# RMS-norm statistics kept one token to a partition, and matmuls on constants added to the two-map attention of a two-block transformer kernel

## What was changed

Sums of squares: the squared chunk becomes the stationary operand, 128 tokens at a time, with two columns of ones moving. PO then has one token to a partition and two equal columns for each group of 128 tokens. The root and the reciprocal work on W/128 columns (`rcol`). A new function, `spread`, brings the reciprocals to all partitions: for each 128 tokens one matmul with the column, repeated 128 times, as stationary operand and the identity as moving one, into PO, from which `xr` reads them. PO is held until the norm's last `xr`, and what writes PO next waits for that.

Attention: `keep_busy` puts matmuls of the matrix of ones with 256 columns of constants into the auxiliary bank that the step's transposes will overwrite, ahead of the wait for the combined map: four in each of the first two "c" steps, one in each of the others.

```diff
@@ -330,7 +330,7 @@
 
 
 SEMAPHORES = ["small", "x_in", "hi", "lo", "raw_used", "unit", "pm_act", "pm_dve", "aux", "aux_act", "aux_dve",
-              "silu_c", "mod", "sq", "sumsq", "sd", "rinv", "xr", "hhi", "hlo", "xres",
+              "silu_c", "mod", "sq", "sumsq", "sd", "rinv", "rspread", "xr", "hhi", "hlo", "xres",
               "zsq", "zss", "zsd", "z", "ztr", "vcopy", "gel", "avn", "mixm", "othi", "otlo",
               "negm", "p", "pt_act", "pt_dve", "ptr", "pv", "snk", "snkx", "o", "ocs", "ocss", "ocsd", "ocn",
               "cv1", "cvd", "silu", "prod", "ghi", "glo", "lg", "lx", "lxd", "lr", "la", "lm", "ls", "lh", "ly", "zn", "adap", "score", "sadd", "cstdma", "rowsdma", "mixdma", "biasdma", "cmb",
@@ -398,6 +398,7 @@
         silr = sb("silr", 256)
         sel = sb("sel", 2)
         maskb = sb("maskb", 192)
+        rcol = sb("rcol", 8)
         nsink = sb("nsink", 16)
         assert cursor[0] <= 229344, cursor[0]
 
@@ -484,7 +485,11 @@
             return T[:, a:a + W]
 
         def rinv_of(n, W):
-            return tslot(2) if W == 512 else X[:, 7 * 512 + 256:8 * 512]
+            return PO[:, 0:W]
+
+        def last_piece(n):
+
+            return (n, 2 * KD - 1 if n in (0, 2) else KD - 1)
 
         def moving(u):
 
@@ -861,7 +866,8 @@
             def root(n, W):
 
                 act.wait_ge(*at("sumsq", (n, 7)))
-                act.activation(rinv_of(n, W), PO[:, 0:W], ACT.Sqrt, scale=1.0 / D, bias=eps[:, 0:1]).then_inc(*tick("sd", n))
+                act.activation(rcol[:, 0:W // 128], view(PO[:, 0:W // 64], "p (t z) -> p t z", z=2)[:, :, 0], ACT.Sqrt,
+                               scale=1.0 / D, bias=eps[:, 0:1]).then_inc(*tick("sd", n))
 
             root(0, 512)
             act.wait_ge(*at("prep", "lam"))
@@ -1363,7 +1369,7 @@
             arow_copy(0)
             arow_copy(1)
             dve.wait_ge(*at("sd", 0))
-            dve.reciprocal(rinv_of(0, 512), rinv_of(0, 512)).then_inc(*tick("rinv", (0, 0)))
+            dve.reciprocal(rcol[:, 4:8], rcol[:, 0:4]).then_inc(*tick("rinv", 0))
             ada_first_done(0)
             arow_copy(2)
             ada_first_done(1)
@@ -1382,13 +1388,10 @@
                     for s in range(len(pieces) + 1):
                         if s < len(pieces):
                             k, whos = pieces[s]
-                            part = whos if len(pieces) > KD else [0]
-                            if n not in (0, 7) and k == 0:
-                                q = slice(part[0] * 256, part[0] * 256 + 256) if len(pieces) > KD else slice(0, W)
-                                dve.reciprocal(r[:, q], r[:, q]).then_inc(*tick("rinv", (n, part[0])))
-                            if k == 0:
-                                dve.wait_ge(*at("rinv", (n if n != 7 else 6, part[0] if n else 0)))
+                            if n not in (0, 7) and s == 0:
+                                dve.reciprocal(rcol[:, 4:4 + W // 128], rcol[:, 0:W // 128]).then_inc(*tick("rinv", n))
                             if s == 0:
+                                dve.wait_ge(*at("rspread", n if n != 7 else 6))
                                 dve.wait_ge(*at("mod", v + 1))
 
                             if s >= 3:
@@ -1678,9 +1681,22 @@
                         g = attention_steps(st)[-1]["grp"]
                         pe.wait_ge(*at("pm_dve", ("PO", st, g)))
                     elif n:
-                        pe.wait_ge(*at("sd", n - 1 if n != 8 else 6))
+                        pe.wait_ge(*at("xr", last_piece(n - 1)))
                 pe.wait_ge(*at("sq", (n, k)))
-                pe.matmul(PO[:, 0:W], ones, sqslot(k, W), start=(k == 0), stop=(k == 7)).then_inc(*tick("sumsq", (n, k)))
+                nt = W // 128
+                for t in range(nt):
+                    ins = pe.matmul(PO[:, 2 * t:2 * t + 2], sqslot(k, W)[:, t * 128:t * 128 + 128], ones[:, 0:2],
+                                    start=(k == 0 and t == 0), stop=(k == 7 and t == nt - 1))
+                ins.then_inc(*tick("sumsq", (n, k)))
+
+            def spread(n, W):
+
+
+                pe.wait_ge(*at("rinv", n))
+                for t in range(W // 128):
+                    ins = pe.matmul(PO[:, t * 128:t * 128 + 128], rcol[:, 4 + t:5 + t].to_broadcast([P, 128]), ident,
+                                    start=(t == 0), stop=(t == W // 128 - 1))
+                ins.then_inc(*tick("rspread", n))
 
             def mix(st):
 
@@ -1695,6 +1711,12 @@
                             ins = pe.matmul(dst[:, t * 256:t * 256 + 256], vt[:, tt * 640 + j * 128:tt * 640 + j * 128 + 128],
                                             wsT[:, j * 256:j * 256 + 256], start=True, stop=True)
                         ins.then_inc(*tick("aux", key))
+
+            def keep_busy(dst, m):
+
+
+                for _ in range(4 if m < 2 else 1):
+                    pe.matmul(dst[:, 0:256], ones, cst[:, 0:256], start=True, stop=True)
 
             def attn(st):
                 steps = attention_steps(st)
@@ -1738,13 +1760,17 @@
                     if 0 <= m < len(steps):
                         x = steps[m]
                         k, nc_ = x["kind"], x["nk"] // 128
+                        if k == "c":
+                            dst = take(("T", st, m, 0))
+                            keep_busy(dst, m)
                         pe.wait_ge(*at("cmb" if k == "c" else "p", (st, m)))
                         pieces = [Ps[m % 2][:, (e * 512 if k != "m" else e * x["nk"]) + c * 128:(e * 512 if k != "m" else e * x["nk"]) + c * 128 + 128]
                                   for e in range(len(x["slots"])) for c in range(nc_)]
                         per = len(pieces) // t_banks(x)
                         for b in range(t_banks(x)):
                             key = ("T", st, m, b)
-                            dst = take(key)
+                            if k != "c":
+                                dst = take(key)
                             for c in range(per):
                                 ins = pe.transpose(dst[:, c * 128:c * 128 + 128], pieces[b * per + c], ident)
                             ins.then_inc(*tick("aux", key))
@@ -1753,7 +1779,7 @@
                         x = steps[m]
                         if x["slots"][0] == 0:
                             if m == 0:
-                                pe.wait_ge(*at("sd", {"L0": 0, "L1": 2, "M1": 6}[st]))
+                                pe.wait_ge(*at("xr", last_piece({"L0": 0, "L1": 2, "M1": 7}[st])))
                             else:
                                 pe.wait_ge(*at("pm_dve", ("PO", st, steps[m - 1]["grp"])))
                         for b in range(t_banks(x)):
@@ -1821,6 +1847,7 @@
             direct_part(1, 0)
             sumsq(0, 7, 512)
             direct_part(1, 1)
+            spread(0, 512)
             direct_columns(0)
             direct_part(2, 0)
             direct_part(2, 1)
@@ -1835,6 +1862,8 @@
                     for a in late:
                         sumsq(*a)
                     late = []
+                if step[0] == "norm" and step[1] not in (0, 7):
+                    spread(step[1], step[3])
                 if step[0] == "attn":
                     last = UNITS[first_of("out", step[1]) - 1]
                     if is_qk(last):
```

## What the kernel has to compute

```python
def rms_norm(x, gain=None):
    xf = x.astype(jnp.float32)
    y = xf * lax.rsqrt(jnp.mean(xf * xf, axis=-1, keepdims=True) + EPS)
    ...
def modulate(h, shift, scale):
    return h * (1 + scale) + shift

def diff_attn_block(q, k, v, lam):          # 4 heads, two maps each, 32 wide
    s = jnp.einsum('bqhmd,bkhmd->bhmqk', q, k).astype(jnp.float32) * q.shape[-1] ** -0.5
    p = jax.nn.softmax(s, axis=-1)
    pd = p[:, :, 0] - lam * p[:, :, 1]
    return jnp.einsum('bhqk,bkhd->bqhd', pd.astype(v.dtype), v)
```

## Where the time went without the edit

| | |
|---|---|
| time, median of 3 runs | 1857.04 us (1854.72 to 1859.99) |
| the profiled execution | 1859.22 us, span 1857.4 us |
| mean granted TensorE clock | 0.938 of full |
| busy: PE, DVE, ACT | 1715.1 us (92%), 1318.6 us (71%), 825.9 us (44%) |
| chain that ended last | PE 77%, DVE 13%, ACT 4%, issue 2%, DMA 2% |
| all square-sum matmuls (L1683) | 128 records, 48 of 512 columns and 80 of 256 |
| reciprocals of the norms (L1388) | 5 of 128x256 on X, 3 more on T (2 of 128x256, 1 of 128x512) |

### Profiler output for the unedited kernel

The page is one execution under the profiler, slowest core; times in us unless marked ns, Lnnn a source line. Parts: engine busy times, 40 slices in busy tenths (PEclk is TensorE's granted clock), DMA queues, the critical chain, the costliest instruction groups (busy, mean ns, idle before and its releaser), DMA issues.

```text
span 1857.4 us, 28006 instructions
## 1 busy us (share of the span) xinstructions
PE 1715.1 (92%) x11486; PEld 1523.4 (82%) x11486; DVE 1318.6 (71%) x1849; ACT 825.9 (44%) x1185; POOL 150.2 (8%) x155
## 2 busy tenths in 40 slices
PE   5998989899999998889899998957999989889999
PEld 2886677688788876876899997957999979689999
DVE  4676667788888877645577877889888886755453
ACT  3333452543224423535464545483635444436362
POOL 0313000011001100430010000010000000000000
PEclk8998599999999999887999998988999989799999
DMA  9531003243464455310246656636798974124552
GB/s 375 183 133 72 1 1 124 94 165 111 173 244 189 160 202 201 114 69 1 91 145 219 231 178 239 232 118 257 284 350 335 344 272 163 68 91 162 197 169 86
DMA packets 46574, 317.81 MB, mean 171 GB/s; under 512 B 5232, under 2 KB 6256, under 8 KB 12272
## 3 DMA queue, kind: packets, MB, share of 16 engines
q1 hardware_dynamic: 45936, 312.68, 46.5%
q0 software_dynamic: 512, 3.35, 0.5%
HBM read 314.96 MB, written 1.05 MB: 170 GB/s over the span
## 4 chain that ended last, share of the span: by engine, by line
PE 77%; DVE 13%; ACT 4%; issue 2%; DMA 2%; POOL 2%; POOLq 0%; DVEq 0%; SPq 0%; ACTq 0%
PE PM L1497 20%; PE PM L1499 20%; PE PM L1498 20%; PE PO L1765 4%; PE PM L1729 4%; DVE wlo L938 3%; PE PX L1749 2%; DVE acc L967 2%; ACT whi L651 1%; PE PO L1683 1%; PE PX L1662 1%; DVE Hlo L1408 1%; PE PM L1571 1%; DVE T L1398 1%; PE PM L1572 1%
## 5 line engine op out<-in xcount | busy, mean ns | idle before, releaser
L1497 PE MATMUL PM<-Hhi,whi 128*128 128x256 f32 (+1 forms) x1686 | 527.6, 313 | 22.8 <-DVE Hlo L1343 17.4
L938 DVE TENSOR_TENSOR wlo<-raw,whi 128x2048 fp32r<-128x2048 f32 (+3 forms) x204 | 444.4, 2178 | 136.1 <-ACT whi L651 135.6
L1499 PE MATMUL PM<-Hhi,wlo 128*128 128x256 f32 (+1 forms) x1686 | 522.3, 310 | 0.0
L1498 PE MATMUL PM<-Hlo,whi 128*128 128x256 f32 (+1 forms) x1686 | 522.3, 310 | 0.0
L651 ACT ACTIVATE whi<-raw 128x2048 fp32r<-128x2048 f32 (+3 forms) x204 | 365.2, 1790 | 135.5 <-PE PM L1499 83.5
L1497 PEld LDWEIGHTS PM<-Hhi,whi 128*128 128x128 f32 x1686 | 322.8, 191 | 52.0 <-issue 28.2
L1498 PEld LDWEIGHTS PM<-Hlo,whi 128*128 128x128 f32 x1686 | 323.0, 192 | 16.3 <-issue 0.2
L1499 PEld LDWEIGHTS PM<-Hhi,wlo 128*128 128x128 f32 x1686 | 322.8, 191 | 16.5
L1497 PE MATMUL PM<-Ghi,whi 128*128 128x256 f32 (+1 forms) x864 | 267.6, 310 | 0.8 <-DVE X L1113 0.8
L1499 PE MATMUL PM<-Ghi,wlo 128*128 128x256 f32 (+1 forms) x864 | 263.3, 305 | 0.0
L1498 PE MATMUL PM<-Glo,whi 128*128 128x256 f32 (+1 forms) x864 | 263.2, 305 | 0.0
(11 more groups left out here) (210 smaller groups left out, 2287.9 us busy)
## 6 DMA issues: line engine op xcount, KB each, us to landing
raw<-in_ada SPq DMA_DIRECT2D x104, 1024.0 KB, 5.3
raw<-in_wm SPq DMA_DIRECT2D x93, 1024.0 KB, 5.1
raw<-in_wl SPq DMA_DIRECT2D x68, 1024.0 KB, 5.3
raw<-in_wl SPq DMA_DIRECT2D x32, 704.0 KB, 4.1
raw<-in_wm SPq DMA_DIRECT2D x5, 768.0 KB, 4.5
raw<-in_wm SPq DMA_DIRECT2D x4, 704.0 KB, 4.0
X<-in_x SPq DMA_DIRECT2D x1, 2048.0 KB, 11.9
bias<-in_bias POOLq DMA_DIRECT2D x1, 2048.0 KB, 10.5
```

The source lines that it names most:

```text
L938: dve.tensor_tensor(wslot(wlo, i, usize(u)), slot_raw(n, usize(u)), wslot(whi, i, usize(u)).bitcast(F32), ALU.subtract)\
L1497: pe.matmul(out, st_hi, mv_hi, start=first, stop=False)
L1498: pe.matmul(out, st_hi, mv_lo, start=False, stop=False)
L1499: return pe.matmul(out, st_lo, mv_hi, start=False, stop=last)
```

## Forecast, written ahead of the run

TensorE was taken to stand still at norm boundaries and to bound the attention's "c" steps at half clock. Norms -11 us and attention -16 us sum to -27 us: 1830 us, range 1812 to 1852.

## Timing with the edit

New time over old: 0.9953, so close to no change.

The changed kernel takes 1846.74 us (median of 8 runs, 1842.04 to 1850.94) against 1855.01 us for the kernel before, measured beside it (8 runs, 1853.04 to 1859.99): ratio 0.9953, 95% interval 0.9936 to 0.9969. That is 8 us faster where 27 us were forecast. The profiled execution took 1850.94 us, span 1849.1 us, mean granted clock 0.955 (before 0.938).

The account below looks back on a forecast made before the run.

Parts of the forecast that it names:

- Attention, forecast -16 us: Two-map attention's "c" steps: added matmuls lift TensorE's half clock; -27 us, bursts cost 14 us, first "b" steps -3 us.
- the groups: First two "c" steps of each attention: the two bursts of added matmuls, at half clock, cost 14 us.
- the other gains: Attention: 12 long steps at 1.8 us and 8 short at 0.7 us give -27 us; first "b" steps -3 us.
- Start, forecast 0 us: Norm 0, at the kernel's start: waits for weights and gives nothing.
- cost about the same either way: Norms' sums of squares: narrow or wide, about the same cost, so no gain or loss.
- norm 0 waits for weights: Kernel's start: the reason given for norm 0 giving nothing.
- Later norms, forecast -11 us: Norm boundaries: five of 256 tokens give about 1.2 us each, norm 1 2.5 us, norm 2 2.7 us.
- The first mis-sized term: Norm boundaries: the spread's two or four narrow fp32 matmuls take 0.5 to 1.0 us with the hand-over.
- The second term: Norm boundaries: wait for VectorE ahead of the reciprocal; the forecast gave it no time.
- The way to the other side: Attention: clock stays at 0.50, 36 added matmuls add 30 to 40 us, about 1880 us; slower had chance 0.15.

## Review

### Why the prediction was half right

**In sum.** The forecast was -27 us and the kernel became 8.3 us faster. In the two traces the start is 12.3 us slower where the forecast had no change, everything outside the start and the attention gives 3.6 us where the norms were to give 11 us, and the attention gives 17.0 us where 16 us were expected. The measured 1846.74 us lies within the stated 1812 to 1852 us only because the range was wide: two of the three terms were far off, in the same direction.

**Attention, forecast -16 us: right in mechanism, and the size came out, partly by luck.** The argument was that the "c" steps are bound by a TensorE at half clock and that fuller matmuls would lift it. With only the attention's matmuls added to the kernel before, the time fell from 1855.86 to 1839.15 us, and in the whole change's trace the two attentions are 10.9 and 6.1 us shorter. A long step takes 2.96 us in place of 4.66 us (forecast: 1.8 us less, measured 1.7). The full clock came after the first group of four added matmuls, not after both: the second group ran at full clock already, so the groups took 10.5 us in the two attentions together (3.6 and 1.8 us in L0, 3.3 and 1.8 us in L1) where the forecast had 14 us, and the other gains came out about 2.5 us smaller than forecast. In the kernel before, TensorE had been busy without a gap from 175 to 225 us at a granted clock of 0.50 (1.2 GHz). What it did in that stretch was mostly scores over 32 of the 128 rows, transposes of 128 columns and products of 64 columns. With four 128x128 matmuls of 256 columns in each of the first two steps and one in each later step it ran at 2.4 GHz.

The Trainium skill, "TensorE: Matmul & The Clock Gate", Part 1, says that the throttled state is the default and that activity releases it. The trace agrees (from 0.50 to 1.00 after the first four added matmuls), with the addition that here the absence of idle time was not enough.

**Start, forecast 0 us, with sums that "cost about the same either way": wrong, and the main cause of the small gain.** Norm 0's first scaled piece came 10.8 us later, at 53.2 us instead of 42.4 us (with the norms' change alone, whose start is the same code, at 49.5 us). With norm 0 alone put back into its old form the changed kernel took 1837.44 us instead of 1846.74 us. The forecast priced the narrow sums by their own durations, and at the same clock that was right: eight records of two columns take 1.05 us at full clock, two of 512 columns 1.10 us. It left out the clock of everything around them. In the kernel before, the first sums of 512 columns over the full array were running when the clock rose, at 17.7 us; with two moving columns it stayed at 1.2 GHz until 43.8 us, and the untouched products of the modulation took 1.93 us each instead of 1.06 us. The last of the first four ended at 36.0 us and not at 27.7 us: 8.3 of the 10.8 us.

That the clock does it, and not the number or order of the matmuls, was shown by putting fourteen wide matmuls of no use into the idle time ahead of the sums. The first three sums and the next product then ran at full clock (2.79 and 1.07 us), and from the first sum to the end of the fourth product it was 18.1 us in place of 21.5 us, although the clock fell at 18.0 us, as the fourth sum began. An estimate from these durations: with the full clock throughout, the same eight sums and four products would take 8 x 0.93 + 4 x 1.07 = 11.7 us, less than the 13.3 us of the kernel before, whose first sums ran at half clock. So the larger number of narrow matmuls is not what cost the time. The remaining 2.5 us of the 10.8 us are not taken apart by any run. TensorE waits 0.90 us for the reciprocal and spends 2.07 us on the spread, in its order ahead of the remaining modulation. With the spread moved back the first piece came at 50.4 us, but without moving it 49.5 us was measured too. The loads wait for the buffers that the products free: the next load after the first six is issued at the end of the third product, at 32.4 us and no longer at 25.7 us, and the first slice of the page moves 285 GB/s and no longer 375.

The start was dismissed with "norm 0 waits for weights". It does so only at its end, and the waits for loads (about 4 us of the kernel before) are no buffer against a TensorE that is slower for 20 us and issues the loads late.

**Later norms, forecast -11 us: right in direction, too large.** Root and reciprocal came out at 0.43 us together (forecast 0.35 us). The first mis-sized term is the spread, 0.5 to 1.0 us in the forecast. It runs after the narrow sums or an idle moment, and in norms 1 to 5 at half clock: 1.22 us for 256 tokens and 2.08 us for 512. In norms 6 and 8 it took 0.71 us. From the root's start to the first piece:

| norm | before, us | after, us |
|---|---|---|
| 1 | 4.11 | 2.64 |
| 2 | 2.51 | 3.10 |
| 3 | 2.29 | 1.77 |
| 4 | 3.11 | 2.48 |
| 5 | 3.18 | 3.09 |
| 6 | 3.71 | 2.98 |
| 8 | 2.30 | 1.26 |
| sum | 21.2 | 17.3 |

Norm 2 also lost its second reciprocal of 1.75 us, so the gross gain is 5.6 us; after changes elsewhere 3.6 us are left. In norm 8 the spread ran at full clock, and there the gain is 1.03 us, close to the forecast 1.2 us.

The second term was put at nothing: the wait for VectorE itself. The forecast took its chain from norms 1 and 3, where the reciprocal follows the root at once. In norms 2, 4, 5 and 6 of the changed kernel VectorE, whose instructions run in order, is still at the modulation when the root is done. Norm 5 of the changed kernel, in the timeline:

```profile
1286.21 0.26 ACT L869 ACTIVATE rcol<-PO,eps 128x2 f32<-128x2 f32 x1 [1.10 <-PE PO L1688]
...
1287.82 0.16 DVE L1392 RECIPROCAL rcol<-rcol 128x2 f32<-128x2 f32 x1
1288.03 1.22 PE L1697 MATMUL PO<-cst,rcol 128*128 128x128 f32 x4 [1.86 <-DVE rcol L1392]
```

The reciprocal begins 1.35 us after the root's end (0.94 us before the change), so the shorter root gave nothing there, and norm 5 gained 0.1 us. In norm 6 that wait is 1.76 us, and with the spread at full clock the gain is still only 0.7 us. The norms' change by itself, with the attention left alone, makes the kernel slower: 1864.10 us against 1856.94 us, ratio 1.0037 (1.0022 to 1.0053).

**The way to the other side** was seen in the wrong place. The forecast feared that the attention's clock would stay at half; it rose. The clock was lost at the start, where the 512-column sums were taken away.

**Not settled.** The runs of one kernel differ by 5 to 14 us among themselves, so a gain of some 3 us, as that of the warmed-up start, is read in a trace and cannot be read from a median (1846.27 us, no lower than the changed kernel's). The gain of the later norms is read from the traces and not seen in the times: with them changed and norm 0 old the kernel took 1837.44 us, and with the attention's matmuls alone 1839.15 us, 1.7 us apart, with four runs each that spread over 4.6 and 12 us. Whether the one added matmul in each later step is needed once the clock is up, and which of the three kinds of work in the "c" steps went with the low clock, no run tells.

### What to carry to other kernels

In this kernel a matmul had two prices: its own duration, and what went with it in the clock of the matmuls beside it. Before wide matmuls are replaced by narrow ones, look at what else TensorE runs in that stretch. Where a stretch shows TensorE busy throughout at a granted clock of 0.50, it is worth trying what was tried here: a few full matmuls at its start and one in each step. When two ideas arrive in one change, time each by itself: here one gave 17 us and the other cost 7. And before a shift in one trace is put down to an edit, look for a second trace of the same code: here its first piece came at 49.5 and at 53.2 us.

### What the runs showed of the hardware

- TensorE can be busy without a gap and stay at 1.2 GHz: 171.3 to 225.9 us of the kernel before, by the trace's record of the clock. Having reached 2.4 GHz it can fall while it works: at 18.0 us of the warmed-up kernel, as the fourth of the two-column sums began (TensorE was busy for 15.1 of the next 16 us, at 0.50).
- VectorE's scaled pieces take as long with the reciprocal read from PSUM (0.47 us for 128x256) as from SBUF (0.48 us).
- VectorE's reciprocal goes by the columns, and steeply: 3.35 us for 512, 1.75 us for 256, 0.17 us for 2 or 4.
